# Gate columns of two branches by a seven-product scheme, in one decoder step on one core

## The chip, the cores and the metric

The kernel runs on one core of a Trainium2 chip. The metric is the device time of one execution, in microseconds (us); it is told as the median of three runs. A profile is one further execution, recorded by the hardware profiler. The engines are TensorE (PE, with its weight loads PEld), VectorE (DVE), ScalarE (ACT), GpSimd (POOL) and SyncE (SP), which here only issues DMA transfers.

## What is computed

One layer of a decoder trunk for 512 prompt tokens and 64 sample tokens (8 sequences of 8), so 576 token rows, all in 32-bit floats. What matters here, cut from the reference:

```python
h = x * (1 + sc1) + sh1                       # 576 x 1024
z = einsum('btd,de->bte', h, w_in) + b_in     # 1024 x 6212, among them 3 x 1024 gate columns
y_a = conformer_conv(...)                     # branch A, 576 x 512
y_b = attend(q, k, v, qi, ki, wi)             # branch B: the 128 (prompt) or 66 (sample) best keys of each row, then softmax
y_c = chunk_sgu(...)                          # branch C
g_a, g_b, g_c = split(sigmoid(gate_logits), 3)
merged = g_a * (y_a @ w_pa) + g_b * (y_b @ w_pb) + g_c * (y_c @ w_pc)
x = layer_norm(ALPHA * x + (1 + g1) * (merged @ w_o), ...)
x = layer_norm(ALPHA * x + (1 + g2) * moe(h2), ...)   # 16 experts, two of them per token
```

## The kernel before

Activations lie with features on the 128 partitions and tokens along the free axis. `HT` is h in 8 slices of 128 features, each 576 tokens wide, and the tokens are taken in two halves of 288 (`HALF`). A gate tile is 128 gate columns for one half of the tokens: 8 matmuls of 128x128 weights against 128x288 tokens, summed in one PSUM bank. A projection tile (`proj`) is 4 such matmuls, since a branch has 512 features. Each 4-byte matmul of the program stands as two rows in the trace, so a pair of gate and proj, 12 matmuls, is 24 rows.

The middle of the program is one list, `full_plan()`, that every engine walks in the same order. For each branch, in the order A, C, B, for 8 column blocks `f` and 2 halves `h`, it has a gate tile and a proj tile: 48 pairs. Behind the pairs of A and C stand `sides`: the steps of the attention branch B, which are spread there. For a query tile i these are `dots` (scores on TensorE, rectified and summed by VectorE in lines 1619 to 1630), `tk` (rounds that select the best keys, eight at a time, all of it on VectorE in lines 1351 to 1354), `lg` (logits, with the bias, the maximum and the normalizing on VectorE in lines 1646 to 1661 and the exponential on ScalarE), `pt` (TensorE transposes the probabilities, VectorE copies them, line 1674) and `pv` (TensorE, copied by VectorE, line 1688). `kit` and `kts` transpose cached keys.

Gate and proj tiles take turns in three PSUM banks (`mm`, the first three). A tile may be written once the tile three places before it in the list has been released. A gate tile is released by ScalarE's tanh (line 1200), which writes `GT`, a proj tile by ScalarE's copy to `PJ` (line 1207). GpSimd then adds one to the tanh (line 912), multiplies by `PJ` and adds to `MG` (lines 917 and 918; 915 in branch A), and counts `merged`. The tanh of a pair waits until the pair two before it has been merged. The last two pairs of all are merged by VectorE (lines 1748 and 1750). After them the output projection (line 1966) and the experts (lines 2317 and 2336) follow.

The weights of a branch come in two loads of 4 column blocks each, gate and proj together; two such loads are in SBUF at a time, so a load is issued when the last tile that uses the load two before it is done. `prepare_rows()` makes row vectors for the normalization from loads that SyncE issues behind the step ("pv", "s").

Two more waits are touched. The transposes of the small parameters ("par", right after the input transposes) wait for 13 small loads, those of `conv_k` ("ck", later) for a load of their own, issued by ScalarE in line 1060. In the expert part GpSimd writes each block of 32 rows with an indirect DMA (line 970), whose descriptors it makes itself.

## Time and profile before

| | us |
|---|---|
| median of 3 runs | 1078.62 |
| lowest and highest | 1078.43, 1080.89 |
| the profiled execution | 1084.15 |
| its span, first to last instruction | 1081.9 |
| TensorE busy in it | 1011.3 |
| VectorE busy in it | 501.3 |

The span is cut in the page into 40 slices of 27.0 us. Branch A's pairs run from 275.9 us to 401.1 us, those of C from 406.3 us to 539.9 us, those of B from there to 638.7 us; the experts begin at 738.0 us.

How to read the rows: a row of a timeline has the start, the duration, the engine, the line, the operation, what it writes and reads, and in brackets how long the engine had been idle before it and what ended that. An answer on windows has the stretch and its length, then the busy us (and instructions) of TensorE, its weight loads, VectorE, ScalarE and GpSimd, then TensorE's granted clock as a share of full speed, the DMA share and GB/s. A group has its busy us and the mean ns of one, and behind the second bar the idle us before its instructions and what ended them.

### The profile page before, as it was taken

The numbers are of one execution on the slowest core, as the hardware profiler recorded it, in microseconds if no ns is written. First come the engines' busy times: TensorE is split into PE (matmuls) and PEld (weight loads), VectorE is DVE, ScalarE is ACT, GpSimd is POOL, SyncE is SP. The second block draws the span as 40 slices with busy tenths as digits, with TensorE's granted clock in tenths as the row PEclk, the third lists the DMA queues.
The fourth block names the chain that finished last, engine by engine and source line by source line (L and its number), as shares of the span: only waits on it lengthen the run. The fifth ranks groups of instructions, "written<-read, shape, count | busy, mean of one in ns | idle before, by whom it ended". The sixth has DMA issues, their size and how long they took to land. (4 is left out here: it accounts for less than half of the span.)

```text
span 1081.9 us, 22584 instructions
## 1 busy us (share of the span) xinstructions
PE 1011.3 (93%) x9176; PEld 681.2 (63%) x9176; DVE 501.3 (46%) x1294; ACT 188.3 (17%) x444; POOL 262.7 (24%) x288
## 2 busy tenths in 40 slices
PE   4999999999999999999999999977999999998982
PEld 3677778467776767677777764564655555554541
DVE  2122999983477878763104006677133121110146
ACT  2010112113222122221111100111111111110103
POOL 0010003634221222223336410001221224321144
PEclk8899999999999999999999999976999999998996
DMA  9954744545406124131091236243899899999974
GB/s 303 310 124 131 215 157 145 209 158 195 146 15 186 44 68 152 40 114 38 9 237 40 91 100 260 69 185 118 339 368 380 307 415 400 419 417 422 359 173 88
DMA packets 93998, 214.91 MB, mean 199 GB/s; under 512 B 23572, under 2 KB 48407, under 8 KB 89797
## 3 DMA queue, kind: packets, MB, share of 16 engines
q1 hardware_dynamic: 78388, 186.20, 48.1%
q0 software_dynamic: 6672, 19.67, 6.0%
q10 hardware_dynamic: 8841, 7.64, 2.6%
q8 instruction: 74, 1.21, 0.5%
q14 instruction: 23, 0.19, 0.0%
HBM read 201.12 MB, written 16.92 MB: 202 GB/s over the span
## 5 line engine op out<-in xcount | busy, mean ns | idle before, releaser
L1932 PE MATMUL banks<-arena 128*128 128x288 f32 (+7 forms) x1842 | 446.4, 398 | 5.7 <-issue 2.1
L1932 PEld LDWEIGHTS banks<-arena 128*128 128x128 f32 (+2 forms) x1842 | 331.8, 192 | 113.0 <-issue 31.7
L2317 PE MATMUL banks<-arena 128*32 128x256 f32 x3136 | 185.2, 388 | 6.1 <-issue 4.9
L2317 PEld LDWEIGHTS banks<-arena 128*32 128x32 f32 x3136 | 103.5, 111 | 79.2 <-issue 12.3
L1856 DVE TENSOR_TENSOR arena<-arena,banks 128x128 f32<-128x128 f32 x49 | 14.1, 289 | 221.0 <-ACT arena L1246 220.9
L2336 PE MATMUL banks<-arena 128*32 128x256 f32 x1568 | 96.2, 385 | 4.5 <-DVE arena L1871 4.5
L912 POOL TENSOR_SCALAR arena<-arena 128x288 f32<-128x288 f32 x46 | 45.0, 979 | 198.9 <-ACT arena L1200 198.9
L970 POOL DMA_INDIRECT expert_rows<-arena,ints x44 | 43.0, 977 | 196.3 <-ACT arena L1257 196.3
L1323 DVE SCALAR_TENSOR_TENSOR arena<-arena 128x512 f32<-128x512 f32 x120 | 82.0, 742 | 0.0
L1946 PE MATMUL banks<-arena 128*128 128x288 f32 x256 | 69.7, 430 | 2.7 <-DVEq L1341 2.7
L2336 PEld LDWEIGHTS banks<-arena 128*32 128x32 f32 x1568 | 46.4, 109 | 37.1 <-DVE arena L1871 5.0
L1946 PEld LDWEIGHTS banks<-arena 128*128 128x128 f32 x256 | 50.0, 200 | 19.3 <-DVEq L1341 4.4
L1966 PE MATMUL banks<-arena 128*128 128x512 f32 x128 | 56.5, 594 | 1.1 <-DVE arena L1750 1.1
L1936 PE MATMUL banks<-arena 128*128 128x128 f32 (+7 forms) x295 | 45.0, 283 | 12.4 <-DMA arena<-constants 5.3
L1936 PEld LDWEIGHTS banks<-arena 128*128 128x128 f32 (+7 forms) x295 | 33.5, 147 | 25.8 <-issue 13.7
L1200 ACT ACTIVATE arena<-banks,arena 128x288 f32<-128x288 f32 x48 | 24.1, 502 | 132.2 <-PE banks L1932 128.7
L876 POOL TENSOR_TENSOR arena<-arena 9x512 f32<-9x512 f32 x8 | 13.2, 1652 | 124.0 <-ACTq L1095 123.9
L1246 ACT ACTIVATE arena<-banks 128x128 f32<-128x128 f32 x49 | 13.6, 278 | 165.5 <-PE banks L2317 165.5
L1966 PEld LDWEIGHTS banks<-arena 128*128 128x128 f32 x128 | 23.7, 189 | 29.0 <-issue 29.0
L858 POOL TENSOR_TENSOR arena<-arena 128x1 f32<-128x1 f32 (+1 forms) x15 | 8.4, 562 | 118.4 <-DVE arena L1304 118.4
L1257 ACT ACTIVATE arena<-banks,arena 128x256 f32<-128x256 f32 x44 | 20.9, 475 | 79.5 <-PE banks L2336 79.5
L1327 DVE SCALAR_TENSOR_TENSOR arena<-arena 128x64 f32<-128x64 f32 x120 | 33.3, 336 | 0.0
(303 smaller groups left out, 928.6 us busy)
## 6 DMA issues: line engine op xcount, KB each, us to landing
arena<-in_w_e_gate SPq DMA_DIRECT2D x16, 2048.0 KB, 13.6
arena<-in_w_e_up SPq DMA_DIRECT2D x16, 2048.0 KB, 16.0
arena<-in_w_e_down SPq DMA_DIRECT2D x16, 2048.0 KB, 21.5
arena<-in_w_ada SPq DMA_DIRECT2D x8, 2048.0 KB, 10.4
arena<-in_w_in SPq DMA_DIRECT2D x8, 2048.0 KB, 9.9
...
```

What stands on the lines that cost most here:

```text
L912: own.link(pool.tensor_scalar(GT[:, z, :], GT[:, z, :], 1.0, None, ALU.add))
L970: pool.indirect_dma_start(quarters, bass.IndirectOffsetOnAxis(ints[:, I_DEST + d:I_DEST + d + 1], 0), YR[:, yr_of(d), :], None).then_inc(s ...
L1200: act.activation(GT[:, n % 2, :], mm.tile(key)[:, 0:HALF], ACT.Tanh, bias=PARH[:, r:r + 1], scale=0.5).then_inc(mm.free(key), 1)
L1257: act.activation(YR[:, yr_of(d), :], banks[6 + d % 2][:, 0:256], ACT.Copy, scale=WBLK[:, d:d + 1]).then_inc(ev("yo_up"), 1)
L1323: stt(ACC[:, j, 0:SEQ], arena[:, bass.ds(w + (A_AE + j * EXT), SEQ)], arena[:, bass.ds(w + (A_CK + j * CW), 1)], ACC[:, j, 0:SEQ], ALU.mul ...
L1327: stt(acc_s[j], old_s(j, w), arena[:, bass.ds(w + (A_CK + j * CW), 1)], acc_s[j], ALU.mult, ALU.add).then_inc(conv_n, 1)
L1932: last = pe.matmul(out, a, b, start=k == 0, stop=k == len(pairs_) - 1)
L1936: return pe.transpose(out, src, ident[0:src.shape[0], 0:src.shape[0]])
L1946: return pe.matmul(early_in(key).tile(key)[:, 0:HALF], a_rows[:, k, a:a + P], HT[:, k, h * HALF:h * HALF + HALF], start=k == 0, stop=k == ...
L1966: last = pe.matmul(ps, MG[:, k, t * P:t * P + P], w[k], start=k == 0, stop=k == KT - 1)
L2317: last = pe.matmul(out, HG[:, g % 2, k, a:a + BLK], both_weights(i, k, c), start=k == 0, stop=k == KT - 1)
L2336: last = pe.matmul(banks[6 + b % 2][BLK * c:BLK * c + BLK, 0:256], HETB[:, b % 2, k, :], w[:, k, 256 * c:256 * c + 256], start=k == 0, sto ...
```

## The change

For branches C and B the gate columns are taken in 8 blocks, m = 0 to 3 for C and m = 4 to 7 for B. A block is a two-by-two block matrix product: two column blocks (2(m mod 4) and the next) and the two halves of the tokens on the outside, two halves of the 1024 features (4 slices each) on the inside. It is computed with seven products (k = 1, 2, 6, 5, 3, 7, 4 in this order, the sums in Winograd's form) of 4 matmuls each, 28 in place of 32. The four proj tiles of a block stand between them as before, but in the order (a, 0), (a, 1), (b, 1), (b, 0), and the four steps of `sides` keep their numbers: side 0 behind products 1 and 2, side 1 behind product 6 and a proj tile, side 2 behind products 5, 3 and a proj tile, side 3 at the end of the block.

The sums are made by VectorE:

- `halves()`, once, behind the last tile of branch A: four subtractions of 128x1152, which make the token sums.
- `sums(m)`, once for each block: four operations of 128x512 on the weights. `sums(0)` stands behind side 12 in branch A, `sums(m + 1)` behind product 7 of block m.
- `seven()`: six steps for each block with seven additions of 128x288, out of PSUM and partly back into it. Product 1 is copied to SBUF by ScalarE. The four finished tiles lie in the banks of products 2, 3, 7 and 4, and ScalarE's tanh releases these only after VectorE's addition; the banks of products 6 and 5 are released by VectorE itself.

Each product of TensorE waits for its weight sum and token sum, and, as before, for the bank that the tile three places before it had.

```diff
-    for x in "AC":
-        for f in range(KT):
-            for h in range(2):
-                plan += [("gate", x, f, h), ("proj", x, f, h)] + sides[n]
-                n += 1
-    plan += [("gate", "B", 0, 0), ("pv", "s"), ("gate", "B", 0, 1), ("proj", "B", 0, 0), ("proj", "B", 0, 1)]
-    for f in range(1, KT):
+    for f in range(KT):
         for h in range(2):
-            plan += [("gate", "B", f, h), ("proj", "B", f, h)]
+            plan += [("gate", "A", f, h), ("proj", "A", f, h)]
+            plan += [("halves",)] if (f, h) == (KT - 1, 1) else []
+            plan += sides[n]
+            n += 1
+            plan += [("sums", 0)] if (f, h) == (KT - 2, 0) else []
+
+    for m in range(8):
+        x, a, b = "CB"[m // 4], 2 * (m % 4), 2 * (m % 4) + 1
+        side = lambda k: sides[16 + 4 * m + k] if x == "C" else [("pv", "s")] if (m, k) == (4, 0) else []
+        seven = lambda *ks: [("seven", x, m, k) for k in ks]
+        plan += seven(1, 2) + side(0) + seven(6) + [("proj", x, a, 0)] + side(1) + seven(5, 3) + [("proj", x, a, 1)] + side(2)
+        plan += seven(7) + ([("sums", m + 1)] if m < 7 else []) + [("proj", x, b, 1)] + seven(4) + [("proj", x, b, 0)] + side(3)
+        plan += {5: [("rows", "p")], 6: [("rows", "s")]}.get(m, [])
...
+    part, cross = V(A_PART, HALF), V(A_CROSS, HALF)
+    h_quarters = [HT[:, NJ * k:NJ * k + NJ, HALF * h:HALF * h + HALF] for k in range(2) for h in range(2)]
+    t_sums = [V(A_T12, NJ, HALF), V(A_T12 + NJ * HALF, NJ, HALF), h_quarters[1], V(A_T4, NJ, HALF)]
+    s_sums = [V(A_SUMS, NJ, P), V(A_SUMS + 512, NJ, P), V(A_S4, NJ, P)]
+
+    def w_quarters(m):
+        w = wslot(("g", "CB"[m // 4], m // 2 % 2)).rearrange("p (k n) -> p k n", k=KT)
+        n1, n2 = (slice(256 * (m % 2) + P * z, 256 * (m % 2) + P * z + P) for z in range(2))
+        return w[:, 0:NJ, n1], w[:, NJ:KT, n1], w[:, 0:NJ, n2], w[:, NJ:KT, n2]
+
+    tile_of = {2: (0, 0), 3: (0, 1), 7: (1, 1), 4: (1, 0)}
+    seven_key = lambda m, k: ("seven", "CB"[m // 4], m, k)
+    added = lambda m, k: (ev("seven_added"), 7 * m + {2: 1, 6: 2, 5: 3, 3: 4, 7: 6, 4: 7}[k])
+    w_summed = lambda m, k: (ev("halves_summed"), 4 * m + k + (4 if m else 0))
+    t_summed = lambda k: (ev("halves_summed"), 4 + k)
+
+    def gate_up(x, f, h):
+        if x == "A":
+            return mm.taken(("gate", x, f, h))
+        m = 4 * "CB".index(x) + f // 2
+        return mm.taken(seven_key(m, {v: k for k, v in tile_of.items()}[f % 2, h]))
...
-                pool.wait_ge(*mm.taken(("gate", x, f, h)))
+                pool.wait_ge(*gate_up(x, f, h))
...
-        act.dma_start(CKN[0:CW, :], I["conv_k"][0]).then_inc(ev("convk_in"), 16)
+        act.dma_start(CKN[0:CW, :], I["conv_k"][0]).then_inc(ev("small_in"), 16)
...
+            elif kind == "seven":
+                _, x, m, k = key
+                if k == 1:
+                    act.wait_ge(*mm.full(key))
+                    if m:
+                        act.wait_ge(*added(m - 1, 4))
+                    act.activation(part, mm.tile(key)[:, 0:HALF], ACT.Copy).then_inc(mm.free(key), 1)
+                elif k in tile_of:
+                    f, h = 2 * (m % 4) + tile_of[k][0], tile_of[k][1]
+                    n = pair_no[(x, f, h)]
+                    act.wait_ge(*added(m, k))
+                    act.wait_ge(ev("merged"), n - 1)
+                    r = R_G + "ABC".index(x) * KT + f
+                    act.activation(GT[:, n % 2, :], mm.tile(key)[:, 0:HALF], ACT.Tanh, bias=PARH[:, r:r + 1], scale=0.5).then_inc(mm.free(key), 1)
...
+        def halves():
+
+            x11, x12, x21, x22 = h_quarters
+            t1, t2, t3, t4 = t_sums
+            dve.wait_ge(*mm.full(("proj", "A", KT - 1, 1)))
+            for n, (out, a, b) in enumerate(((t1, x12, x11), (t2, x22, t1), (t3, x22, x12), (t4, x21, t2))):
+                dve.wait_ge(*(t_summed(n) if n else w_summed(0, 4)))
+                tt_(out, a, b, ALU.subtract).then_inc(ev("halves_summed"), 1)
+
+        def sums(m):
+
+            dve.wait_ge(*arrived_at[("g", "CB"[m // 4], m // 2 % 2)])
+            if m:
+                dve.wait_ge(*mm.full(seven_key(m - 1, 3)))
+                dve.wait_ge(*t_summed(4) if m == 1 else w_summed(m - 1, 4))
+            w11, w12, w21, w22 = w_quarters(m)
+            for n, (out, a, b, op) in enumerate(((s_sums[0], w21, w22, ALU.add), (s_sums[1], s_sums[0], w11, ALU.subtract),
+                                                 (s_sums[2], w12, s_sums[1], ALU.subtract), (w21, w11, w21, ALU.subtract))):
+                if n:
+                    dve.wait_ge(*w_summed(m, n))
+                tt_(out, a, b, op).then_inc(ev("halves_summed"), 1)
+
+        def seven(key, ps):
+
+            _, x, m, k = key
+            ps = ps[:, 0:HALF]
+            if k == 2:
+                dve.wait_ge(*mm.taken(seven_key(m, 1)))
+                tt_(ps, ps, part, ALU.add).then_inc(ev("seven_added"), 1)
+            elif k == 6:
+                dve.wait_ge(*added(m, 2))
+                tt_(part, ps, part, ALU.add).then_inc(ev("seven_added"), 1)
+                dve.wait_ge(*added(m, 6))
+                dve.sem_inc(mm.free(key), 1)
+            elif k == 5:
+                tt_(cross, ps, part, ALU.add).then_inc(ev("seven_added"), 1)
+                dve.wait_ge(*added(m, 5))
+                dve.sem_inc(mm.free(key), 1)
+            elif k == 3:
+                tt_(ps, ps, cross, ALU.add).then_inc(ev("seven_added"), 1)
+            elif k == 7:
+                dve.wait_ge(*added(m, 3))
+                tt_(part, ps, part, ALU.add).then_inc(ev("seven_added"), 1)
+                dve.wait_ge(ev("seven_added"), 7 * m + 5)
+                tt_(ps, ps, cross, ALU.add).then_inc(ev("seven_added"), 1)
+            elif k == 4:
+                dve.wait_ge(*added(m, 7))
+                tt_(ps, ps, part, ALU.add).then_inc(ev("seven_added"), 1)
...
-                if key == ("pv", "s"):
-                    prepare_rows()
...
-                pe.wait_ge(ev("small_in"), 16 * 13)
+                pe.wait_ge(ev("small_in"), 16 * 14)
...
+            elif kind == "seven":
+                _, x, m, k = key
+                w11, w12, w21, w22 = w_quarters(m)
+                x11, x12, x21, x22 = h_quarters
+                s1, s2, s4 = s_sums
+                t1, t2, t3, t4 = t_sums
+                if k == 1:
+                    got(("g", x, m // 2 % 2))
+                if k in (5, 6, 3, 7):
+                    pe.wait_ge(*w_summed(m, {5: 1, 6: 2, 3: 3, 7: 4}[k]))
+                if k in (5, 6, 7, 4) and m == 0:
+                    pe.wait_ge(*t_summed({5: 1, 6: 2, 7: 3, 4: 4}[k]))
+                w, h_ = {1: (w11, x11), 2: (w12, x21), 5: (s1, t1), 6: (s2, t2), 3: (s4, x22), 7: (w21, t3), 4: (w22, t4)}[k]
+                last = group(ps[:, 0:HALF], [(w[:, j, :], h_[:, j, :]) for j in range(NJ)])
...
-    nc = bacc.Bacc("TRN2", target_bir_lowering=False, num_devices=1)
+    nc = bacc.Bacc("TRN2", target_bir_lowering=False, num_devices=1, dynamic_dma_scratch_size=8192)
```

How the order of instructions moves. VectorE in branch A, at the scores of query tile 3 (TENSOR_SCALAR from banks is a head's score, MAX and MATCH_REPLACE are a selection round), before:

```order
L1351 MAX arena<-arena 128x8 [waits dve_own]
L1352 MATCH_REPLACE arena<-arena 128x384 [waits dve_own]
L1354 TENSOR_SCALAR arena<-arena 128x384 [waits dve_own]
L1619 TENSOR_SCALAR arena<-banks,arena 128x512 [waits at_full,dve_own]
L1622 TENSOR_SCALAR arena<-banks,arena 128x512 [waits at_full,at_free1]
L1624 TENSOR_TENSOR arena<-arena 128x512 [waits at_free2]
L1622 TENSOR_SCALAR arena<-banks,arena 128x512 [waits at_full,dve_own]
```

and now, with lines 1732, 1735 and 1737 for what was 1619, 1622 and 1624:

```order
L1732 TENSOR_SCALAR arena<-banks,arena 128x512 [waits at_full,dve_own]
L1735 TENSOR_SCALAR arena<-banks,arena 128x512 [waits at_full,at_free1]
L1737 TENSOR_TENSOR arena<-arena 128x512 [waits at_free2]
L1427 TENSOR_TENSOR arena<-arena 128x512 [waits slot_in3,dve_own]
L1427 TENSOR_TENSOR arena<-arena 128x512 [waits halves_summed] x2
L1427 TENSOR_TENSOR arena<-arena 128x4x128 [waits halves_summed]
L1735 TENSOR_SCALAR arena<-banks,arena 128x512 [waits at_full]
L1737 TENSOR_TENSOR arena<-arena 128x512 [waits at_free0]
```

The four operations of `sums(0)` (line 1427) stand between the second and the third head's scores.

VectorE at the end of the fourth pair of branch C, before: the last round of the selection for query tile 3 and the first logits of that tile.

```order
L1352 MATCH_REPLACE arena<-arena 128x512 [waits dve_own]
L1351 MAX arena<-arena 128x8 [waits dve_own]
L1352 MATCH_REPLACE arena<-arena 128x512 [waits dve_own]
L1354 TENSOR_SCALAR arena<-arena 128x512 [waits dve_own]
L1646 SCALAR_TENSOR_TENSOR arena<-banks,arena 128x512 [waits bias_in,at_full,t_full,dve_own]
L1655 ISA arena<-arena 128x512 [waits dve_own]
L1655 ISA arena 128x1
```

And now, at the end of block 0, where line 1759 is what was 1646:

```order
L1402 MAX arena<-arena 128x8 [waits dve_own]
L1403 MATCH_REPLACE arena<-arena 128x512 [waits dve_own]
L1405 TENSOR_SCALAR arena<-arena 128x512 [waits dve_own]
L1449 TENSOR_TENSOR arena<-banks,arena 128x288 [waits seven_added,mm_full,dve_own]
L1451 TENSOR_TENSOR banks<-banks,arena 128x288 [waits seven_added]
L1427 TENSOR_TENSOR arena<-arena 128x512 [waits halves_summed,mm_full,slot_in3]
L1427 TENSOR_TENSOR arena<-arena 128x512 [waits halves_summed] x2
L1427 TENSOR_TENSOR arena<-arena 128x4x128 [waits halves_summed]
L1454 TENSOR_TENSOR banks<-banks,arena 128x288 [waits seven_added,mm_full]
L1759 SCALAR_TENSOR_TENSOR arena<-banks,arena 128x512 [waits at_full,bias_in,t_full]
```

Between the selection (1402 to 1405) and the logits (1759) now stand the two additions of product 7 (1449 and 1451), the four of `sums(1)` (1427) and the addition of product 4 (1454).

TensorE at the same place, before: a `pv`, the fourth pair of branch C and the logits of tile 3 (2161).

```order
L2202 MATMUL banks<-arena 64x128 [waits t_free0,t_free1,at_free1]
L2202 MATMUL banks<-arena 64x128 x5
L1932 MATMUL banks<-arena 128x288 [waits slot_in3,mm_free0]
L1932 MATMUL banks<-arena 128x288 x7
L1932 MATMUL banks<-arena 128x288 [waits slot_in3,mm_free1]
L1932 MATMUL banks<-arena 128x288 x3
L2161 MATMUL banks<-arena 128x512 [waits at_free2]
L2161 MATMUL banks<-arena 128x512 [waits at_free0]
```

And now (2043 is the matmul line, 2315 `pv`, 2274 the logits): `pv`, then product 7, a proj tile, product 4, a proj tile, the logits.

```order
L2315 MATMUL banks<-arena 64x128 [waits t_free0,t_free1,at_free1]
L2315 MATMUL banks<-arena 64x128 x5
L2043 MATMUL banks<-arena 128x288 [waits halves_summed,mm_free1]
L2043 MATMUL banks<-arena 128x288 x3
L2043 MATMUL banks<-arena 128x288 [waits slot_in3,mm_free2]
L2043 MATMUL banks<-arena 128x288 x3
L2043 MATMUL banks<-arena 128x288 [waits halves_summed,mm_free0]
L2043 MATMUL banks<-arena 128x288 x3
L2043 MATMUL banks<-arena 128x288 [waits slot_in3,mm_free1]
L2043 MATMUL banks<-arena 128x288 x3
L2274 MATMUL banks<-arena 128x512 [waits at_free2]
L2274 MATMUL banks<-arena 128x512 [waits at_free0]
```

Gate and proj of one pair have become four groups of 4 matmuls. The last of them takes bank 1 (`mm_free1`), which is the bank of product 7, three places before it.

## Rows read from the trace of the kernel before

**Rows 1.** The page: busy time by engine, and 40 slices of VectorE.
```profile
PE 1011.3 (93%) x9176; PEld 681.2 (63%) x9176; DVE 501.3 (46%) x1294; ACT 188.3 (17%) x444; POOL 262.7 (24%) x288
...
DVE  2122999983477878763104006677133121110146
```

**Rows 2.** Windows of the trace: busy us (instructions) by engine; clock; DMA.
```profile
406.30:438.15 31.85, 31.85 (x194) 22.74 (x193) 28.73 (x72) 6.37 (x16) 10.13 (x12) 1.00 0.37 122
...
438.15:481.20 43.05, 42.32 (x331) 30.04 (x325) 27.26 (x72) 11.54 (x27) 10.12 (x12) 1.00 0.19 56
...
540.00:639.80 99.80, 98.39 (x419) 75.94 (x418) 15.76 (x18) 13.79 (x30) 41.96 (x44) 1.00 0.36 101
```

**Rows 3.** Timeline of TensorE in branch B: start, us, engine, line, operation.
```profile
591.84 46.86 PE L1932 MATMUL banks<-arena 128*128 128x288 f32 x192 [0.30 <-PE banks L1932]
```

**Rows 4.** Timeline of TensorE, around the fourth and fifth pair of branch C.
```profile
435.11 1.13 PE L2161 MATMUL banks<-arena 64*128 64x512 f32 x4
...
438.15 6.09 PE L1932 MATMUL banks<-arena 128*128 128x288 f32 x24
```

**Rows 5.** Window from one selection to the next logits on VectorE, and its waits.
```profile
404.04:438.52 34.48, 34.48 (x216) 24.44 (x213) 30.23 (x74) 6.88 (x18) 11.18 (x18) 1.00 0.41 139
...
L1674 DVE COPY arena<-banks 128x384 f32<-128x384 f32 x6 | 3.1, 553 | 0.7 <-DVE arena L1688 0.5 <-PE banks L1936 0.3
...
L1688 DVE COPY arena<-banks 128x128 f32<-128x128 f32 x4 | 1.2, 292 | 0.9 <-PE banks L2202 0.8
```

**Rows 6.** Timeline of VectorE: the operation at the end of that window.
```profile
438.52 0.69 DVE L1646 SCALAR_TENSOR_TENSOR arena<-banks,arena 128x512 f32<-128x512 f32 x1
```

**Rows 7.** Timeline: nearest single operations of VectorE, ScalarE and GpSimd.
```profile
383.51 0.69 DVE L1624 TENSOR_TENSOR arena<-arena 128x512 f32<-128x512 f32 x1
...
633.57 0.46 DVE L1750 TENSOR_TENSOR arena<-arena 128x288 f32<-128x288 f32 x1
...
410.70 0.50 ACT L1200 ACTIVATE arena<-banks,arena 128x288 f32<-128x288 f32 x1 [0.53 <-PE banks L1932]
...
413.00 0.80 POOL L917 TENSOR_TENSOR arena<-arena 128x288 f32<-128x288 f32 x1 [0.77 <-ACT arena L1207]
```

**Rows 8.** Timeline: VectorE and GpSimd both at work, one window in branch B.
```profile
574.57 1.23 DVE L1364 TENSOR_TENSOR arena<-arena 128x1024 f32<-128x1024 f32 x1
...
575.83 1.70 DVE L1365 TENSOR_TENSOR arena<-arena 128x1024 f32<-128x1024 f32 x1
...
574.65 1.80 POOL L917 TENSOR_TENSOR arena<-arena 128x288 f32<-128x288 f32 x1 [0.66 <-ACT arena L1207]
```

**Rows 9.** Timeline of TensorE: a wait and what follows, scores of query tile 3.
```profile
385.04 1.31 PE L2161 MATMUL banks<-arena 64*128 64x384 f32 x2 [0.60 <-DVE arena L1622]
...
386.28 7.33 PE L1932 MATMUL banks<-arena 128*128 128x288 f32 x24
```

**Rows 10.** Windows: the granted clock right behind those waits.
```profile
386.28:389.78 3.50, 3.50 (x10) 2.60 (x10) 2.97 (x9) 0.65 (x2) 0.00 (x0) 0.64 0.00 0
```

**Rows 11.** Timeline of TensorE and VectorE: selection and logits of the sample tokens.
```profile
481.20 5.99 PE L1932 MATMUL banks<-arena 128*128 128x288 f32 x24
...
496.59 0.52 PE L1936 MATMUL banks<-arena 128*128 128x128 f32 x3 [0.35 <-DVE arena L1661]
...
485.71 0.48 DVE L1352 MATCH_REPLACE8 arena<-arena 128x326 f32<-128x326 f32 x1
...
488.80 0.50 DVE L1351 MAX8 arena<-arena 128x8 f32<-128x326 f32 x1 [0.16 <-DVE arena L1688]
...
496.05 0.39 DVE L1661 TENSOR_SCALAR arena<-arena 128x320 f32<-128x320 f32 x1
```

**Rows 12.** Timeline of the SyncE queue: first load of branch B's weights.
```profile
477.38 0.41 SPq L578 DMA_DIRECT2D arena<-in_w_in  x1
```

**Rows 13.** The page: the indirect transfers that GpSimd issues in the expert part.
```profile
L970 POOL DMA_INDIRECT expert_rows<-arena,ints x44 | 43.0, 977 | 196.3 <-ACT arena L1257 196.3
```

**Rows 14.** Timeline of TensorE at the start: the wait for the first weights.
```profile
21.39 3.64 PE L2041 MATMUL banks<-arena 128*32 128x128 f32 x64 [7.00 <-DMA arena<-in_w_ada]
```

55 lines of the change are left out of this document (39 added, 16 removed), and 2 rows, old and new, of the table kinds.

## The prediction

> **What bounds the kernel now.** I read the page first: TensorE is busy for 1011.3 of 1081.9 us, VectorE for 501.3 [rows 1], so in most places only what makes TensorE's list shorter or makes it wait can move the time. The 40 slices show the exception: VectorE, 46% busy on the mean, is at seven and eight tenths in slices 12 to 17, where branch B's selections and softmax stand beside the pairs of A and C [rows 1]. The windows say how close it is there. In the first four pairs of C, 31.85 us, TensorE is busy for all of it and VectorE for 28.73; in the next four VectorE is busy for 27.26 of 43.05, in branch B for 15.76 of 99.80 [rows 2]. The timeline of VectorE then shows that its free time in that first stretch is hardly free: from the end of the selection at 404.04 to the first logits of tile 3 at 438.52, 34.48 us, it waited for TensorE 0.8 us once and 0.3 us once [rows 5, 6]; the rest of its idle time lies in gaps of 0.2 us between steps that depend on each other. It has 34.48 - 1.1 = 33.4 us of work there, against TensorE's 31.85. It copes because nothing on TensorE waits for it at once: gate and proj banks are released by ScalarE.
>
> **What the change removes.** 192 rows of this matmul take 46.86 us, 0.244 us each [rows 3]. A matmul is two rows, a block drops 4 of 32 matmuls: 8 x 0.244 = 1.95 us a block, 8 x 1.95 = 15.6 us in all, all of it on TensorE.
>
> **What it adds to VectorE.** The addition of 288 columns takes 0.46 us and that of 512 takes 0.69 [rows 7], so 1.03 ns a column. An addition in a block: 0.46 + 0.05 to the next one = 0.51. One with a result in PSUM does not stand in the trace; I bound it by 0.46 and by the 0.69 of 512 columns and take 0.46, the row of its own size. `sums`: 4 x (0.69 + 0.04) = 2.9 us. A token sum has 1152 columns: 0.69 + 640 x 0.00103 = 1.35, `halves` 4 x 1.39 = 5.6 us. Upper bound: beside a busy GpSimd the 1024-column addition took 1.70 in place of 1.23, and GpSimd's own of 288 columns 1.80 in place of 0.80 [rows 7, 8]; by 1.70/1.23 these would be 4.0 and 7.7 us.
>
> **Branch A, `sums(0)`.** It stands between the second and third head's scores of tile 3. Just there TensorE already waits for VectorE, 0.60 us before the second half of the logits at 385.04 [rows 9], for the bank that the third head's scores release. All 2.9 us are added to this wait. From both sides: 0 if something later absorbed it, but TensorE has no slack to give back, so 2.9.
>
> **Block 0.** Here the new tie bites. The bank of product 7 is needed by the last proj tile of the block, and is released by VectorE's two additions and a tanh. In VectorE's order these stand behind everything of the first four pairs, the whole last selection included. So: VectorE ends the selection at 404.04 + 2.9 = 406.9. Behind it stand 5.6 (`halves`), the 33.4 of old work, and six additions (2, 6, 5, 3 and two of 7), 6 x 0.51 = 3.1. Sum: 449.0. The tanh takes 0.50 [rows 7] and some 0.1 to start: 449.6. Then the proj tile, 1.95, and the block's last side, logits and scores, which took from 435.11 to 438.15, 3.04 us [rows 4]: TensorE begins block 1 at 454.6, where the fifth pair began at 438.15 [rows 4]. That is 16.5 us later, with the 2.9 in it, and with the matmuls saved in block 0 already counted, since the wait swallows them. Queued behind the waiting additions are `sums(1)`, product 4 and the next logits; the latter start near 453, before TensorE needs their probabilities, so I add nothing.
>
> **Blocks 1 to 7.** In block 1 VectorE has 43.05 - 27.26 = 15.8 us idle [rows 2] and gets 7 x 0.51 + 2.9 = 6.5. No wait, and 1.95 gained. In block 2 the sample tokens' selection and logits form a chain on VectorE. Before, the first half ended at 485.71 + 0.48 = 486.19, 5.0 us behind the start of the ninth pair of C at 481.20; the second half ran from 488.80 and the probabilities were ready at 496.44, 7.64 us; TensorE waited 0.35 us for them at 496.59 [rows 11]. Now: 5.0 + 0.5 (product 2) + 0.45 (the copy between) + 7.64 = 13.6 us behind the start. TensorE used to come there after 24 + 24 rows and the sides, 496.59 - 0.35 - 481.20 = 15.0; with 32 rows it is there after 15.0 - 3.9 = 11.1. It waits 2.5 us, 2.2 more than before. Blocks 3 to 7 have an idle VectorE and groups of 1.95 us: a bank has two groups, 3.9 us, for an addition and a tanh of 1.1 us. They gain 1.95 each.
>
> **TensorE's clock.** After waits of a few tenths around 385.04 the granted clock was 0.64 over the next 3.5 us, part of the time at the lower level, 1.2 GHz [rows 10], and the 24 rows behind took 7.33 us, not 6.09 [rows 4, 9]: 1.24 us. I count that once behind block 0's wait and once in block 2: 2.5 us. Between, in block 0, a slow TensorE costs nothing as long as VectorE is behind. The Trainium skill says this of matmuls that wait again and again (TensorE: Matmul & The Clock Gate, HAM oscillation): each wait can bring the clock down anew. By it the price rises with the number of waits, not with their length; that is a rival below.
>
> **Edits at nothing.** ScalarE's 8 copies of product 1 (0.50 us and less each) lie beside an engine 17% busy [rows 1]. The load of B's weights is issued at 477.38, when the eighth pair ends [rows 12]; it moves with that pair, and `sums(4)` wants it only near the end of block 3. `prepare_rows` loses its long wait and becomes twice five operations of 1024 columns, at most 5 x 1.70 = 8.5 us, while the bank of product 2 is wanted 1.95 x 5 = 9.8 us after product 4: hidden, at worst 0.5. "par" waits for one more load, issued last; 7.00 us of TensorE idle time follow [rows 14], which cover it. The smaller descriptor room: GpSimd's 44 transfers of 0.98 us have 196 us idle before them [rows 13].
>
> One rule speaks against the sums. The Trainium skill (VectorE: DVE Perf Modes, Two Vector instructions with no wait between them) says that an instruction with two tensors in SBUF reads one of them through an interface that is shared with GpSimd. The trace agrees: 1.70 and 1.80 us above. If all sums met a busy GpSimd, `halves` and `sums` would grow by (7.7 - 5.6) + (4.0 - 2.9) = 3.2 us up to block 1; but GpSimd is busy for 11.18 us of the 34.48 [rows 5], and I take this into the range only.
>
> **Sum.** Block 1 starts 16.5 us late; 7 x 1.95 = 13.7 us come back; block 2 gives 2.2 away, the clock 2.5: +7.5 us. Against the profiled execution's own 1084.15 us (span 1081.9) that is 1091.7. This execution was 5.5 us over the median of the runs, so I carry the difference over: 1078.6 + 7.5 = 1086.1 us.
>
> **Rivals.**
> 1. *The clock stays low through block 0.* TensorE waits at seven or so places there. If every group took twice its time, TensorE would become the late one. From its start of the block, 406.3 + 2.9 = 409.2, its 31.85 - 1.95 = 29.9 us of work would be 59.8: block 1 at 469.0 at most, 14.4 us later than above. As some of it would still run at full clock I take 11: 1097. For it: a few tenths of waiting already gave 0.64. Against: the lower clock lasted under 3.5 us and the work behind a wait runs 4 to 8 us. Chance 0.2.
> 2. *Not slower.* VectorE's old work in the window shrinks or the order leaves TensorE enough else to do, so that its lag never reaches the banks: what is paid is `sums(0)` alone. 1078.6 - 15.6 + 2.9 = 1066. It decides at the end of product 7's second addition, in my sum 449.0: 7.5 us earlier, at 441.5, is break-even, and at 438.15 + 2.9 - 1.95 - 5.6 = 433.5, where the last proj tile has no wait left, all is gained. For it: VectorE's mean load of 46%. Against: it works its list in order, and the selection stands ahead of the additions. Chance 0.12.
> 3. *In between*, at no measurable change: the ledger of block 0 is some 7 us too long, because waits that I counted as work shrink. 1078. Chance 0.13.
> 4. *The expert part pays for the smaller descriptor room*: each transfer waits for earlier ones. 1 us for each of 44 gives 1130. Nothing in the trace points at it: 0.03.
> My forecast has 0.52; its own range is 1081 to 1092.
>
> **Range and chances.** The ends leave out about one in ten on each side: 1074, which takes in the third case and the edge of the second, and 1099, which takes in the first and a busy GpSimd. A measurement of this kernel tells 0.3% (3.2 us) from no change. Slower by more: almost all of the forecast, the first and fourth case, 0.73. Within: the third, 0.12. Faster: the second and the rest of the third, 0.15.
>
> **What would show it.** In the new profile: VectorE without idle time from the end of branch A to the two additions of product 7 (lines 1449, 1451), these ending near 449; TensorE waiting several us in total for lines 1438, 1451 and 1774 in block 0, and hardly at all from block 3 on; the fifth pair's place (block 1) near 454.6; a wait of 3 us at the third head's scores of tile 3; branch B shorter by 7.8 us; a slice or two of the granted clock under full between 410 and 455. The forecast is wrong if block 1 starts before 445, or if blocks 4 to 7 show waits for VectorE.

## The result, and the profile after

The changed kernel takes 1084.35 us (median of 10 runs, 1079.66 to 1086.59). The kernel before, run beside it, takes 1080.0 (10 runs, 1072.61 to 1082.77). The ratio is 1.0049, with an interval of 1.0030 to 1.0069: slower by half a per cent, although TensorE has 32 matmuls (64 rows of the trace) less to do. The profiled execution of the changed kernel took 1080.42 us (span 1078.6), that of the kernel before 1084.15 (span 1081.9). The two single executions stand the other way round than the medians, so positions below are compared inside one execution, from a landmark in it.

The page of the kernel after, as [rows 1] of before: busy time (share of the span) and instructions by engine, and 40 slices of VectorE and of TensorE's granted clock.

```profile
PE 998.7 (93%) x9112; PEld 671.5 (62%) x9112; DVE 557.1 (52%) x1386; ACT 191.2 (18%) x452; POOL 271.4 (25%) x288
...
DVE  1122999973377888877332644677323121100137
...
PEclk8999999999999988999999999996999999999996
```

TensorE's busy time falls by 12.6 us and VectorE's grows by 55.8. VectorE's high stretch, which read seven and eight in slices 12 to 17, now reads seven and eight in slices 12 to 19, with four eights in a row. In the clock line the 15th and 16th slice (378 to 431 us) are at eight, the only ones under nine in the three branches.

Block 0, the first four pairs of branch C, is where the time goes. The timeline of TensorE in the kernel after, first the wait at tile 3's third scores in branch A, then from the first products to the start of block 1:

```profile
383.57 1.64 PE L2274 MATMUL banks<-arena 64*128 64x384 f32 x2 [3.39 <-DVE arena L1735]
...
405.46 4.15 PE L2043 MATMUL banks<-arena 128*128 128x288 f32 x16
410.34 0.88 PE L2315 MATMUL banks<-arena 128*64 128x128 f32 x12 [0.73 <-DVE arena L1787]
413.70 0.52 PE L2047 MATMUL banks<-arena 128*128 128x128 f32 x3 [2.48 <-DVE arena L1774]
...
424.29 0.52 PE L2047 MATMUL banks<-arena 128*128 128x128 f32 x3 [1.82 <-DVE arena L1774]
...
430.04 4.15 PE L2043 MATMUL banks<-arena 128*128 128x288 f32 x16 [0.81 <-DVEq L1440]
...
436.65 6.10 PE L2043 MATMUL banks<-arena 128*128 128x288 f32 x24 [1.65 <-DVEq L1444]
445.59 3.54 PE L2043 MATMUL banks<-arena 128*128 128x288 f32 x8 [2.84 <-ACT arena L1258]
449.06 1.44 PE L2274 MATMUL banks<-arena 64*128 64x512 f32 x4
...
452.41 4.15 PE L2043 MATMUL banks<-arena 128*128 128x288 f32 x16
```

Every wait in block 0 is for VectorE, directly (the probabilities of line 1774, the copies of line 1787, the additions of lines 1440 and 1444) or through ScalarE's tanh (line 1258), which itself follows VectorE's additions of product 7. The block takes 46.95 us, 405.46 to 452.41. The same pairs took 31.84 before [rows 2, 4], from 406.31 to 438.15.

The timeline of VectorE in the same kernel says when the bank of product 7 came free (first `halves`, then the end of the selection and what follows it):

```profile
403.18 5.56 DVE L1414 TENSOR_TENSOR arena<-arena 128x1152 f32<-128x1152 f32 x4
...
443.58 0.43 DVE L1405 TENSOR_SCALAR arena<-arena 128x512 f32<-128x512 f32 x1
444.05 0.46 DVE L1449 TENSOR_TENSOR arena<-banks,arena 128x288 f32<-128x288 f32 x1
444.54 0.47 DVE L1451 TENSOR_TENSOR banks<-banks,arena 128x288 f32<-128x288 f32 x1
444.91 2.96 DVE L1427 TENSOR_TENSOR arena<-arena 128x512 f32<-128x512 f32 x4
447.79 0.46 DVE L1454 TENSOR_TENSOR banks<-banks,arena 128x288 f32<-128x288 f32 x1
450.63 0.69 DVE L1759 SCALAR_TENSOR_TENSOR arena<-banks,arena 128x512 f32<-128x512 f32 x1 [2.38 <-PE banks L2274]
```

The selection of the last tile ends at 444.01, and the two additions stand right behind it with no idle time ahead of them. The first idle time of more than a few tenths comes at 450.63, behind everything that block 0 put on VectorE. From `halves` to there VectorE never waited for TensorE, so TensorE's lower clock in between did not make the list longer. The windows of the kernel after show it as shares, to be read beside [rows 2, 5]:

```profile
402.80:415.00 12.20, 8.65 (x59) 5.83 (x57) 11.06 (x21) 2.73 (x7) 6.16 (x7) 1.00 0.83 296
415.00:430.00 15.00, 12.07 (x47) 7.66 (x46) 13.51 (x35) 2.33 (x6) 2.53 (x3) 0.77 0.30 88
430.00:449.00 19.00, 14.47 (x60) 10.06 (x60) 16.98 (x35) 2.10 (x5) 5.74 (x6) 0.93 0.00 0
```

The position of each stage, counted from the first pair of branch A (275.87 before, 271.60 after), says what each contributes:

| Landmark | before | after | later by |
|---|---|---|---|
| the pair behind tile 3's third scores starts (386.28; 385.14) | 110.41 | 113.54 | 3.13 |
| block 0 starts (406.31; 405.46) | 130.44 | 133.86 | 3.42 |
| block 1 starts (438.15; 452.41) | 162.28 | 180.81 | 18.53 |
| block 2 starts (481.20; 493.53) | 205.33 | 221.93 | 16.60 |
| block 3 starts (511.11; 525.66) | 235.24 | 254.06 | 18.82 |
| branch B starts (539.93; 552.56) | 264.06 | 280.96 | 16.90 |
| output projection starts (639.84; 644.78) | 363.97 | 373.18 | 9.21 |
| the span ends (1081.9; 1078.6) | 806.03 | 807.0 | 0.97 |

So the scheme costs 9.2 us up to the output projection. Behind it 8.2 us come back in this pair of executions, in code that the scheme does not touch; the last experiment and the section on the hardware take this up. Another 4.3 us (275.87 - 271.60) lie ahead of branch A. That part is scatter in the main: branch A starts between 270.97 and 276.68 us in the 13 profiles of this document, with early and late starts in kernels of either kind.

Block 2, the one other place that loses, on TensorE after. The bracketed wait is for the sample tokens' probabilities, where [rows 11] had 0.35:

```profile
500.53 4.16 PE L2043 MATMUL banks<-arena 128*128 128x288 f32 x16
507.52 0.66 PE L2047 MATMUL banks<-arena 128*128 128x128 f32 x3 [2.83 <-DVE arena L1774]
507.97 7.58 PE L2043 MATMUL banks<-arena 128*128 128x288 f32 x24
```

### The profile page after: what moved, and what is told of

It reads as the page before. It is cut to its first block and busy times, and to the rows that moved or that the text cites. A ratio compares the mean times of both kernels' runs of the same rounds, so it can differ in the third digit from the quotient of the medians.

```text
span 1078.6 us, 22620 instructions
## 1 busy us (share of the span) xinstructions
PE 998.7 (93%) x9112; PEld 671.5 (62%) x9112; DVE 557.1 (52%) x1386; ACT 191.2 (18%) x452; POOL 271.4 (25%) x288
## 5 line engine op out<-in xcount | busy, mean ns | idle before, releaser
L2043 PE MATMUL banks<-arena 128*128 128x288 f32 (+6 forms) x1778 | 438.1, 402 | 11.0 <-ACT arena L1258 2.8
L2043 PEld LDWEIGHTS banks<-arena 128*128 128x128 f32 (+2 forms) x1778 | 323.4, 194 | 118.2 <-issue 31.7
L2444 PE MATMUL banks<-arena 128*32 128x256 f32 x3136 | 181.8, 383 | 4.3 <-issue 3.1
L2463 PE MATMUL banks<-arena 128*32 128x256 f32 x1568 | 96.5, 386 | 4.4 <-DVE arena L1982 4.4
L2047 PE MATMUL banks<-arena 128*128 128x128 f32 (+7 forms) x295 | 47.2, 293 | 23.3 <-DVE arena L1774 7.8
L2057 PE MATMUL banks<-arena 128*128 128x288 f32 x256 | 65.1, 409 | 2.7 <-DVEq L1392 2.7
L2057 PEld LDWEIGHTS banks<-arena 128*128 128x128 f32 x256 | 47.3, 189 | 17.8 <-DVEq L1392 4.4
L2077 PEld LDWEIGHTS banks<-arena 128*128 128x128 f32 x128 | 23.7, 189 | 29.0 <-issue 29.0
L954 POOL TENSOR_TENSOR arena<-arena 128x288 f32<-128x288 f32 x30 | 29.2, 974 | 40.2 <-ACT arena L1244 38.9
L1258 ACT ACTIVATE arena<-banks,arena 128x288 f32<-128x288 f32 x32 | 16.0, 501 | 103.6 <-DVE banks L1446 40.3
```

The lines of the kernel that those rows point to most:

```text
L954: own.link(pool.tensor_tensor(PJ[:, z, :], GT[:, z, :], PJ[:, z, :], ALU.mult))
L1258: act.activation(GT[:, n % 2, :], mm.tile(key)[:, 0:HALF], ACT.Tanh, bias=PARH[:, r:r + 1], scale=0.5).then_inc(mm.free(key), 1)
L2043: last = pe.matmul(out, a, b, start=k == 0, stop=k == len(pairs_) - 1)
L2047: return pe.transpose(out, src, ident[0:src.shape[0], 0:src.shape[0]])
L2057: return pe.matmul(early_in(key).tile(key)[:, 0:HALF], a_rows[:, k, a:a + P], HT[:, k, h * HALF:h * HALF + HALF], start=k == 0, stop=k == ...
L2077: last = pe.matmul(ps, MG[:, k, t * P:t * P + P], w[k], start=k == 0, stop=k == KT - 1)
```

## Experiments

My theory was that of the prediction: the change loses because block 0 lasts as long as VectorE's list of work there, and everything else is small. Rivals were that one of the smaller edits (merged semaphore, descriptor room) costs, that the clock behind the waits is the cost rather than the list, or that a single position in the order is to blame and can be mended. Each kernel below was timed beside the kernel before. The medians of the latter in these comparisons were 1078.7 to 1079.8 us.

### The two small edits by themselves

merge_only is the kernel before with the load of conv_k counted with the other small loads:

```diff
-        act.dma_start(CKN[0:CW, :], I["conv_k"][0]).then_inc(ev("convk_in"), 16)
+        act.dma_start(CKN[0:CW, :], I["conv_k"][0]).then_inc(ev("small_in"), 16)
-                pe.wait_ge(ev("small_in"), 16 * 13)
+                pe.wait_ge(ev("small_in"), 16 * 14)
-                pe.wait_ge(ev("convk_in"), 16)
+                pe.wait_ge(ev("small_in"), 16 * 14)
```

> The kernel before, with one edit of the change: the load of conv_k counts with the 13 small loads, so the transpose of the parameters waits for it too. In the change's profile this transpose stood alone at 19.43 us, between idle times of 2.64 and 2.11 us, where before there was one idle time of 7.00 us, and the next 12 rows of the first projections took 3.19 us in place of 6.12. Theory (the edit keeps TensorE's clock up at the start): 2.9 us less, a ratio near 0.997, and the 12 rows at 3.19. Rival (the clock there is chance from run to run): ratio 1.000, and the 12 rows may be either. The forecast took this edit at nothing.

Measured: 1078.57 us, ratio 0.9988 (0.9972 to 1.0004). The 12 rows took 4.87 us, neither 3.19 nor 6.12; the section on the hardware shows that they vary from execution to execution. TensorE at the start of this kernel; one wait has become two with nearly the same end ([rows 14] had 7.00 in one piece, ended at 21.39):

```profile
19.27 0.36 PE L1936 MATMUL banks<-arena 72*128 72x72 f32 x1 [2.76 <-DMA arena<-in_conv_k]
21.70 3.64 PE L2041 MATMUL banks<-arena 128*32 128x128 f32 x64 [2.07 <-DMA arena<-in_w_ada]
```

room_only is the kernel before with the smaller room for descriptors:

```diff
-nc = bacc.Bacc("TRN2", target_bir_lowering=False, num_devices=1)
+nc = bacc.Bacc("TRN2", target_bir_lowering=False, num_devices=1, dynamic_dma_scratch_size=8192)
```

> The kernel before, with the smaller room for GpSimd's descriptors (8192) as the only edit. Behind the merges the change's profile took 433.8 us to its end, that of before 442.1. Theory (this is chance: the clock behind two or three waits, and the wait for weights at 983 us): ratio 1.000, indirect transfers of 0.98 us and experts as long as before within the spread. Rival (the room changes the expert part): some us, in either direction, and the same transfers longer or shorter than 0.98 us.

Measured: 1077.19 us, ratio 0.9977 (0.9959 to 0.9995). Neither edit costs anything. The smaller room even comes out 0.05 to 0.4% ahead, which I had not expected, and no trace shows where. after_unmerged is the changed kernel with conv_k's own semaphore and wait put back:

```diff
-        act.dma_start(CKN[0:CW, :], I["conv_k"][0]).then_inc(ev("small_in"), 16)
+        act.dma_start(CKN[0:CW, :], I["conv_k"][0]).then_inc(ev("convk_in"), 16)
...
-                pe.wait_ge(ev("small_in"), 16 * 14)
+                pe.wait_ge(ev("small_in"), 16 * 13)
...
-                pe.wait_ge(ev("small_in"), 16 * 14)
+                pe.wait_ge(ev("convk_in"), 16)
```

> The changed kernel with the load of conv_k counted by itself again, so that the transpose of the parameters waits for the 13 small loads only, as before. Theory (the merge keeps the clock up at the start): 2.9 us slower than the change, ratio to the kernel before near 1.0075, idle time of 7 us before the first weights and 12 rows at some 6 us behind. Rival (chance): ratio as the change's, 1.005.

Measured: 1084.99 us, ratio 1.0054 (1.0037 to 1.0071), not to be told from the changed kernel. Its block 0 takes 47.09 us, 408.70 to 455.79: the long block is no accident of one execution.

### Less work on VectorE, in both kernels

In both, the rounds of selection for tile 3 are left out but for the first of 16. Of those left out, 13 rounds, 19.6 us of VectorE's work, stood between branch A and the logits that follow block 0:

```diff
-            for r in range(a, b):
+            for r in ((0,) if i == 3 and a == 0 else () if i == 3 else range(a, b)):
```

> The kernel before, with 15 of the 16 selection rounds of query tile 3 left out (VectorE does 13 of them, 19.6 us, between branch A's end and the tile's logits). Theory: TensorE bounds that stretch and waits for none of it, so the time stays: ratio 1.000, at most 1 us less. Rival (VectorE's lag already costs time before the change): several us less.

> The changed kernel, with the same 15 selection rounds of tile 3 left out. Theory (block 0 is as long as VectorE's list there): with 19.6 us less on VectorE nearly all of the 20 us that block 0 took too long (18.5 later start, less 3.4 from branch A, plus the 1.95 that were to be gained: 17) go. Block 1 then starts some 3 us late at most, and the whole is 7 to 11 us faster than the kernel before, ratio 0.990 to 0.994. Rival (the groups wait for each other through the three banks, or the clock, whatever VectorE's load): block 0 still late by 5 us or more, ratio above 0.998.

Measured: before_fewsel 1079.22 us, ratio 0.9997 (0.9978 to 1.0016); after_fewsel 1067.83, ratio 0.9901 (0.9873 to 0.9929). The kernel before gains nothing from the lighter VectorE, the changed one gains 16.5 us. TensorE in after_fewsel, the end of block 0:

```profile
425.59 6.00 PE L2043 MATMUL banks<-arena 128*128 128x288 f32 x24
431.52 0.88 PE L2315 MATMUL banks<-arena 128*64 128x128 f32 x12
432.33 8.04 PE L2043 MATMUL banks<-arena 128*128 128x288 f32 x32
```

Here 32 rows run without a wait where the changed kernel had waits of 1.65 and 2.84 us around the same ones, and all of it at the full clock (8.04 us for 32 rows). Block 0 takes 31.44 us, 411.90 to 443.34, against 46.95: 15.5 us of the 16.5. This pair of runs decides between VectorE's amount of work in block 0 and any cost of the scheme itself: with the same seven products, block 0 is as short as before (31.84).

The two kernels with fewer rounds differ by 11.4 us, but not all of that is the scheme's. From block 0's start to the output projection after_fewsel takes 223.24 us (411.90 to 635.14) against 233.53 in the kernel before, so 10.3 of the 15.6 us taken off TensorE's list arrive there. In block 0 waits of 0.95 and 0.35 us for the probabilities are left, and block 2 has its wait (2.47) and the lower clock behind it. Branch A loses 5.7 us in this execution (136.11 to block 0's start, 130.44 before). The rest comes from the smaller edits and from behind the output projection (last experiment).

### The selection behind the additions

after_latesel is the changed kernel with the last rounds of tile 3's selection put behind product 7's two additions, so that the bank comes free earlier and no work is left out:

```diff
+        late = [k for k in side(2) if k[0] == "tk"] if m == 0 else []
+        if late:
+            plan[:] = [k for k in plan if k not in late]
-        plan += seven(7) + ([("sums", m + 1)] if m < 7 else [])
+        plan += seven(7) + late + ([("sums", m + 1)] if m < 7 else [])
```

> The changed kernel, with the last four selection rounds of tile 3 (6.5 us on VectorE) moved behind the two additions of product 7, so that the bank of that product comes free 6.5 us sooner. VectorE's work is the same. Theory A (the amount of VectorE's work decides, and a sooner bank only moves the wait to the probabilities of tile 3 in block 1): the last wait of 2.84 us in block 0 goes, one of about the same size stands before the transposes of block 1, ratio as the change's within 0.1%, 1.005. Theory B (the place of the additions decides, the tie of the banks to VectorE's row): up to 6 us less, ratio 0.9995.

Measured: 1082.72 us, ratio 1.0034 (1.0006 to 1.0063). The interval takes in the changed kernel's 1.0049 and leaves out theory B's 0.9995. Block 0 is shorter, 42.32 us (410.39 to 452.71), and the wait of 2.84 us for the tanh is gone. TensorE in this kernel, in block 1:

```profile
452.71 2.21 PE L2046 MATMUL banks<-arena 128*128 128x288 f32 x8
455.19 2.21 PE L2046 MATMUL banks<-arena 128*128 128x288 f32 x8 [0.26 <-ACT arena L1261]
459.39 0.63 PE L2050 MATMUL banks<-arena 128*128 128x128 f32 x4 [1.99 <-DVE arena L1777]
```

Now TensorE waits for the probabilities, which stand behind the moved rounds. Block 2 starts 86.70 us behind block 0's start (497.09) where the changed kernel has 88.07: of the 4.6 us gained in block 0, 3.3 are given back in block 1. What counts here, where VectorE has no idle time, is how much it has to do; the order mainly chooses which wait shows it.

### The scheme only where VectorE is idle

If the theory holds, blocks 0 to 2 should be multiplied as before, and only the later ones by seven products. seven_from3 does so from block 3 on, seven_from4 in branch B alone. The core of the edit, with M0 = 3 or 4:

```diff
+    for f in range(2 * M0):
+        for h in range(2):
+            plan += [("gate", "C", f, h), ("proj", "C", f, h)]
+            plan += [("halves",)] if (f, h) == (2 * M0 - 1, 1) else []
+            plan += sides[n]
+            n += 1
+            plan += [("sums", M0)] if (f, h) == (2 * M0 - 1, 0) else []
-    for m in range(8):
+    for m in range(M0, 8):
```

> Seven products only from block 3 on (the last two column blocks of branch C and all of branch B), the first three blocks in the old form; sums(3) and the token sums stand in the third block of C, where VectorE is idle for 7 us at a time. Theory (the products gain 1.95 us a block wherever VectorE is free): 5 x 1.95 = 9.8 us less and no new wait but some tenths, ratio 0.991, faster than both kernels. The merge of the small loads may add 2.9 to this. Rival (the scheme has a price in each block, by banks or clock, that blocks 4 to 7 of the first profile hid): ratio above 0.995.

> Seven products in branch B alone, blocks 4 to 7. Theory: 4 x 1.95 = 7.8 us less, ratio 0.993, and 2 us more than seven_from3. Rival as there.

Measured: seven_from3 (4 runs) 1066.65 us, ratio 0.9879 (0.9863 to 0.9896); seven_from4 1074.6, ratio 0.9966 (0.9944 to 0.9988). The first is 12.2 us faster than the kernel before by the medians (1078.83 there) and 17.7 faster than the changed one. Both kernels hold the smaller edits too. From block 0's start to the output projection it takes 224.43 us (407.79 to 632.22) where the kernel before takes 233.53: 9.1 of the 5 x 1.95 = 9.75 us that five blocks save. The second gained less than its four blocks' 7.8 us, only 1.7 on that stretch (231.81, from 401.42 to 633.23). TensorE in seven_from4 shows why:

```profile
541.72 1.10 PE L2328 MATMUL banks<-arena 64*128 64x512 f32 x2 [2.59 <-DVE arena L1800]
542.75 5.55 PE L2333 MATMUL banks<-arena 128*128 128x64 f32 x32
548.09 40.68 PE L2051 MATMUL banks<-arena 128*128 128x288 f32 x160
```

A new wait of 2.59 us, for VectorE's copies of the last probabilities (line 1800), and slower matmuls behind it. On VectorE of seven_from4 the four subtractions of `halves` stand ahead of those copies, 6.50 us of them:

```profile
531.19 2.98 DVE L1435 TENSOR_TENSOR arena<-arena 128x512 f32<-128x512 f32 x4
534.42 6.50 DVE L1422 TENSOR_TENSOR arena<-arena 128x1152 f32<-128x1152 f32 x4 [0.26 <-PE banks L2051]
540.84 0.42 DVE L1798 COPY arena<-banks 128x256 f32<-128x256 f32 x1
541.29 0.28 DVE L1800 COPY arena<-banks 64x128 f32<-64x128 f32 x1
```

### The same with `halves` one step later

```diff
-            plan += [("halves",)] if (f, h) == (2 * M0 - 1, 1) else []
             plan += sides[n]
+            plan += [("halves",)] if (f, h) == (2 * M0 - 1, 1) else []
```

> As seven_from4 (seven products in branch B alone), with the four subtractions of `halves` queued on VectorE behind the copies of the last probabilities instead of ahead of them. In seven_from4 the four take 6.50 us there, the copies end at 541.5, and the two matmuls that need them start after a wait of 2.59 us; the stretch behind, to the output projection, shows a granted clock of 0.72 and then 0.80 for 14 us, where seven_from3 has 1.00, and its matmuls take 3.3 us longer than the same ones in seven_from3 (5.55 against 3.79, and 40.68 against 39.10). Theory: this one wait is why seven_from4 gained less than its four blocks' 7.8 us. Without it the distance from the scores' last step (528.3) to the output projection shrinks by 2.6 us of wait and 3.3 us of clock, 5.9, and the time is about 1068.7 us, ratio to before about 0.991. Rival: only the wait itself goes and the lower clock comes anyway (the loads of the next weights run there): 1072.0, ratio 0.994. Rival: the place doesn't matter, the copies wait for something else: 1074.6, ratio 0.9966.

> As seven_from3 (seven products from the last block of branch C on), with the same subtractions moved behind VectorE's work of that step. In seven_from3 no matmul waited for them. Theory: where VectorE has idle time around them the place does not matter: 1066.7 us, ratio 0.988, within 0.2% of seven_from3. Rival: they now run into the sums of the next block or the next copies and delay a transpose by 2 to 3 us, with some clock behind it: 1070, ratio 0.991.

Measured: seven_from4_late 1066.17 us, ratio 0.9883 (0.9857 to 0.9908); seven_from3_late 1067.97, ratio 0.9902 (0.9885 to 0.9918). Two VectorE steps exchanged are worth 8.4 us by the medians. VectorE and TensorE in seven_from4_late at the same place:

```profile
538.02 0.28 DVE L1800 COPY arena<-banks 64x128 f32<-64x128 f32 x1
538.22 6.00 DVE L1422 TENSOR_TENSOR arena<-arena 128x1152 f32<-128x1152 f32 x4
...
541.34 1.13 PE L2328 MATMUL banks<-arena 64*128 64x512 f32 x2
542.39 3.79 PE L2333 MATMUL banks<-arena 128*128 128x64 f32 x32
546.02 39.10 PE L2051 MATMUL banks<-arena 128*128 128x288 f32 x160
```

The wait is gone (2.59 us), and the same matmuls take 3.79 and 39.10 us instead of 5.55 and 40.68 (3.34 us). That is the 5.9 us which I expected; on the stretch from block 0 to the output projection it makes 225.84 against 231.81, 5.97. The windows of seven_from4 over the 14 us behind its wait name the cause of the second part, a granted clock under full:

```profile
541.72:548.09 6.37, 6.37 (x34) 5.61 (x35) 0.23 (x1) 0.50 (x1) 0.93 (x1) 0.72 0.83 168
548.09:556.00 7.91, 7.91 (x27) 6.02 (x28) 1.53 (x4) 0.41 (x1) 1.54 (x2) 0.80 0.59 161
```

The rival in which the lower clock comes anyway, from the loads that run there, is out. In seven_from4_late the DMA engines are at least as busy there, and with no wait the clock is full:

```profile
546.02:555.62 9.60, 9.60 (x42) 7.49 (x42) 2.23 (x5) 0.91 (x2) 2.21 (x4) 1.00 1.02 207
```

The two profiles do not show where the remaining 2.4 of the 8.4 us lie: behind the output projection they differ by 1.6 (435.8 and 434.1 us to the end), which is no more than the kernels with the scheme differ there anyway, and branch A starts 2.3 us later in the faster kernel. For seven_from3, where no matmul waited for `halves`, the exchange is worth 0.2% the wrong way, and the intervals overlap: no effect that these runs can tell. The two best versions, seven_from3 and seven_from4_late, cannot be told apart. Both are some 1.2% faster than the kernel before.

This seems to speak against after_latesel, where a change of order gained little. The difference is the idle time: around this place VectorE waits for TensorE for 1.1 to 7.2 us at a time in seven_from4_late, where in block 0 it never did.

### All small edits, and no scheme

One thing was left: the 8.2 us that came back behind the output projection. From that point to the end of the span, the profiles of the four kernels without the scheme have 442.1 (before), 437.9 (merge_only), 436.7 (room_only) and 438.1 (before_fewsel), and the eight with it 433.6 to 435.8. edits_only is the changed kernel with the three branches multiplied as before; the core of the edit is its plan for branch B:

```diff
-    for m in range(8):
+    for f in range(1, KT):
+        for h in range(2):
+            plan += [("gate", "B", f, h), ("proj", "B", f, h)]
+        plan += {3: [("rows", "p")], 5: [("rows", "s")]}.get(f, [])
```

> The changed kernel with all of its smaller edits (one load counted with the others, semaphores merged, 8192 bytes of descriptor room, the rows prepared in branch B instead of behind it) and none of the seven-product blocks: the three branches are multiplied as before. What it is to tell: behind the merges, from the output projection to the end, the four profiles without the scheme have 442.1, 437.9, 436.7 and 438.1 us, and the eight with it 433.6 to 435.8. After the wait of 5.1 us ahead of the experts the granted clock stays at 0.50 for 8.1 to 8.6 us in the four and for 6.0 to 6.7 us in the eight. Theory A: a smaller edit does it (the rows prepared earlier take VectorE's work away there): this kernel has 434 to 436 us behind the merges, its clock rises within 7 us, and the time is about 1080 - 4 = 1076 us, ratio 0.996. Theory B: it comes with the seven products themselves (their effect on what ran before): 437 to 438 us behind the merges, a rise after 8 us or more, and 1078 to 1080 us, ratio 0.998 to 1.000.

Measured: 1075.53 us, ratio 0.9974 (0.9954 to 0.9993), with 436.7 us behind the output projection (635.19 to 1071.9). The windows of edits_only, from the first matmul behind the wait that precedes the experts:

```profile
730.20:736.20 6.00, 4.78 (x36) 3.15 (x40) 5.32 (x20) 2.37 (x3) 0.00 (x0) 0.50 0.88 311
736.20:739.20 3.00, 3.00 (x32) 1.57 (x28) 2.37 (x4) 0.00 (x0) 0.00 (x0) 0.51 0.18 76
...
745.20:751.20 6.00, 6.00 (x72) 3.20 (x71) 4.48 (x16) 0.00 (x0) 1.94 (x2) 0.72 0.16 48
```

and the same windows of the kernel after:

```profile
739.92:745.92 6.00, 4.78 (x36) 3.14 (x40) 5.31 (x21) 2.37 (x3) 0.00 (x0) 0.50 0.86 311
745.92:748.92 3.00, 3.00 (x52) 1.76 (x48) 2.24 (x5) 0.28 (x1) 0.00 (x0) 0.87 0.20 82
...
754.92:760.92 6.00, 6.00 (x84) 4.25 (x84) 5.11 (x19) 0.28 (x1) 1.94 (x2) 1.00 0.26 87
```

The clock rises later without the scheme (0.51 against 0.87 in the second window) and falls once more in the last (0.72 against 1.00). The window left out between them has 1.00 in both. edits_only behaves as the kernel before, so theory B of its expectation holds for the clock: the earlier rise comes with the seven products. For the time neither theory was quite right. The smaller edits together are worth 2.8 us by the ratio (3.2 by the medians, 1075.53 and 1078.69; the interval leaves room for 0.8 to 5.0), though they don't touch this clock. The smaller room alone has nearly the same ratio (0.9977), but the two intervals are too wide to say that it does all of it. The rows prepared earlier cost TensorE nothing: from the first pair of A to the output projection edits_only takes 364.0 us, as the kernel before.

edits_only is also the fair thing to measure the scheme by. Ratio over ratio, all eight blocks are 1.0049 / 0.9974 = 1.0075, some 8 us slower, and five blocks (seven_from3) 0.9879 / 0.9974 = 0.9905, some 10 us faster; each of the two is known to about 0.3%. The second is about what 5 x 1.95 us promised.

The earlier rise explains 2.4 of the 8.2 us. One and the same matmul of the experts stands 42.0 us behind the first one after the wait in the kernel before (776.79 against 734.82), and 39.6 in the one after (779.52 against 739.92). In the 13 profiles it is 41.6 to 42.0 without the scheme and 39.2 to 39.9 with it. The other 6 us lie between this matmul and the end: 305.1 us before, 299.1 after. There the profile of the kernel before is the odd one, since the four others without the scheme have 299.8 to 301.2 us and the eight with it 299.1 to 300.6. So the 6 us are mostly one slow execution, not the change.

## The prediction, step by step

The time was forecast at 1086.1 us, with 1074 to 1099 as the range, and is 1084.35; slower by over 0.3% had a chance of 0.73, and happened. By its steps, the mechanism in block 0 held, while three terms were off and partly cancelled. So a part of the closeness is luck: the change was forecast at +7.5 us and measured at +4.35, and the kernel before, taken at 1078.6, came out at 1080.0 beside it.

- **VectorE's list in block 0 (additions of product 7 end at 449.0).** Held. In the profile they end at 445.01, which is 173.41 us behind the first pair of A; 449.0 was 173.13 behind it. The terms behind it held too: an addition 0.46 to 0.47, with its result in PSUM as well (0.47 at line 1451; the bound was 0.46 to 0.69), `sums` 2.96 (2.9), and `halves` 5.56 from 403.18 (5.6). That the work there decides is shown by the two kernels with fewer rounds; after_latesel fits it.
- **Block 1 starts 16.5 us late.** Measured 18.53. I had put 1.24 us of clock beside the 16.5, so the miss is 0.8. The additions ended 0.28 later than forecast: `Branch A` took 3.4 and not 2.9 (its wait grew by 2.79, from 0.60 to 3.39, and the scores behind it ran at half the clock), and the rest of VectorE's list was 0.2 shorter. The last proj tile took 3.54 us instead of 1.95, and the scores behind it 1.44 instead of 1.13, which is 1.9 us of lower clock for my 1.24.
- **Block 1: no wait, 1.95 gained.** Held, 1.93. **Block 2: 2.2 more waiting than before.** The wait was 2.83, against 2.5, and the 24 rows behind took 7.58 us where such rows take 5.99 at full clock; the block lost 2.22 net where my terms made 2.2 - 1.95 + 1.24 = 1.5.
- **Blocks 3 to 7 gain 1.95 each.** Held: 1.92 in block 3, and 7.69 in branch B's four blocks (16.90 - 9.21).
- **TensorE's clock, 2.5 us.** This step was mis-sized. Each of the waits in A, at the end of block 0 and in block 2 was followed by a clock of 0.50 to 0.62 on the mean of the next 3.5 to 4.5 us. The last two cost 1.59 us each (3.54 - 1.95 and 7.58 - 5.99), and 0.31 more on the scores behind block 0's proj tile, where I had 1.24 each: 3.5 us in all. With it and the smaller misses above, the output projection starts 9.2 us late, not 7.5.
- **Edits at nothing.** Missed in the kernel's favour: edits_only is at 0.9974, some 3 us faster (0.8 to 5.0 by the interval). Whether that is the smaller room (0.9977 by itself) is not shown. That `par` waits for one more load costs nothing, as said (0.9988; and 1.0054 without it against 1.0049).
- **Nothing changes behind the branches.** This was not even listed as a step: TensorE's clock returns 2.2 us earlier at the start of the experts (6.8 us behind the wait against 9.0) and does not fall again. It makes 2.4 us (42.0 - 39.6, last experiment).

The sum with what was measured: 9.2 up to the output projection, -2.4 in the experts, -2.8 for the edits: 4.0 us. The medians differ by 4.35. That the two agree so well is chance, since the -2.8 is known to 2 us only and the other two terms come from single executions. What holds is the direction: the forecast's +7.5 was too much by the two terms that it left at nothing, and by a small amount too little in its main part.

The rivals: the first (clock low through block 0) was seen in part, 0.77 in 415 to 430 and 0.93 in 430 to 449, but VectorE stayed the late one there, and the block did not grow toward its 11 us. The second (not slower) came true when VectorE's list was cut: after_fewsel gives 0.9901, 1067.8 us, for which my sum had 1066. The two numbers are near by luck. That sum gains 12.7 us up to the output projection, and this execution gained 4.6 there (359.35 us from the first pair of A against 363.97). The third (no measurable change) is out, narrowly: the interval begins at 1.0030. The fourth is out, since room_only is not slower.
